# First norm of the first tile ahead of the waits for constants, second tile's rows loaded in the first projection, weight conversions spread over the first delta rule, in a two-layer hybrid decoder on eight cores

## The chip, the cores and the metric

One Trainium2 chip, all 8 cores. Every core runs the same program on its own data: one of 8 prompt sequences and 16 of 128 sample sequences. The metric is the device time in microseconds (us) of the slowest core; lower is better.

## The reference, cut to what matters

A step of two layers on a prompt of 2048 tokens (16 learned meta tokens are put ahead of it) and on samples of 8 tokens with saved state. Model width is 1024.

```python
for i in range(DEPTH):                       # DEPTH = 2
    h = rmsnorm(x, norm_mix[i])
    if i % 2 == 0: m, c, S = gdn_mixer(h, ...)   # gated delta rule
    else:          m, pbuf = pool_mixer(h, ...)  # windows 2/4/8/16
    x = x + m
    h = rmsnorm(x, norm_ffn[i])
    f, fbuf = conv_ffn(h, ...)               # up, conv of width 3, gate, down
    x = x + f
y = rmsnorm(x, norm_final)

def gdn_mixer(h, conv_prev, S0, w_in, ...):
    proj = einsum('bld,de->ble', h, w_in)    # q, k, v, gate z, beta and decay logits
    qkv_c = silu(causal_dwconv(conv_prev, qkv, conv_w))   # width 4
    ...                                      # l2norm of q, k; decay g; chunked delta rule
    o, S = gated_delta_rule(q, k, v, g, beta, S0, chunk)
    return einsum('ble,ed->bld', rmsnorm(o) * silu(z), w_out), conv_new, S
```

## The kernel before, in words

**Tiles and stages.** A core's 2064 prompt rows and 128 sample rows are cut into six tiles, k = 0 to 5. Tile 0 has 272 rows (a chunk of 16 and two of 128), the others 384. A tile goes through P (the norm, then the input projection, its convolution and gates), the delta rule, O (output projection), U0 and D0 (first ConvFFN, up and down), M (pooling mixer), U1 and D1 (second ConvFFN), and the final norm. Activations lie transposed: 128 features on the partitions, rows along the free dimension. The rows of a tile stand in `xT`, the normed bf16 copy in `U`.

**Programs of the engines.** Five hand-ordered streams (`tensor`, `scalar`, `vector`, `gpsimd`, `sync`) are tied by semaphores. Each engine runs its own stream strictly in order. At the start the order is: constants; `*_load(0, s)` for 17 slots (squares of tile 0 on GpSimd and ScalarE, their sum on TensorE, `act_rs`, then eight `dve_norm` on VectorE); `*_proj(0)`; `*_decay(0)`; then the delta rule of tile 0 (`*_chunk`, 172 steps in the order of `first_schedule`) woven with the norm of tile 1 (`*_load(1, s)`, a slot for every ten steps or so); then `*_proj(1)` and its decay; then a loop over the tiles, in which the delta rule of tile k+1 is woven into the stages of tile k.

**Names in the start.** `vecs` holds norm and convolution weights and A_log, one column for each use. `cst` holds the identity, masks and other constants, from which VectorE makes `neg`, `pick` and `idb`. ScalarE makes `nexpA` = exp(A_log), and VectorE negates it. GpSimd fills `ones_m`, `ones_1` and `ones_f`. In the kernel before, GpSimd's first square stands behind waits for `cst`, for `nexpA` and for the masks `msk`.

**Weights.** `w_in` is cut into 16 pieces of 128 x 2048, each two 128-column blocks ("fc") of the projection; a `w_in` piece is 1 MB of f32 in memory and 0.5 MB of bf16 in SBUF. The pieces are used in the order `P_MIXED` = 12, 0 to 7, 13, 8 to 11, 14, 15. All pieces pass through a ring `WS` of seven slots. This text numbers the loads of the ring n = 0, 1, 2, ...: n = 0 to 15 are the projection of tile 0, n = 16 to 31 that of tile 1. Loads 0 to 21 read the f32 weights and cast under way, issued by GpSimd (`pool_weight`, line 773); 0 to 6 are issued at once at the start, and load n + 7 after TensorE has done with load n. Loads from 22 on of the projections read `w16`, a bf16 copy in device memory, issued by SyncE (line 807); the first of them waits until all 17 conversions are done.

**Conversions.** `pool_convert` (line 781) is one DMA, issued by GpSimd, that reads one f32 piece and writes it as bf16 into `w16`. There are 17, for the 16 pieces of `w_in` and the pooling weights. In `pool_chunk` they go out at every fifth step (4, 9, ..., 84) of tile 0's 172 steps. GpSimd has work of its own in steps 12 to 14 (identity), 18 to 20 (q times decay), 24 to 26 (mask), 36 to 38 (`T1`, which waits for ScalarE's step `-li1`), 98 (state of chunk 0, no wait for an earlier chunk), 143 and 149 (states of chunks 1 and 2, each waiting for the chunk ahead). Between 39 and 142 nothing in its stream waits but the halo copy of tile 1's norm.

**Rows.** `sp_rows` issues four DMAs for a tile, two of the eight blocks of 128 features each. SyncE issues tile 0's, then `vecs`, `cst`, then tile 1's, all without a wait. Tile 1's rows are read first by `pool_load(1, 0)` and `act_load(1, 0)`, which stand ahead of the first step of the delta rule in each engine's stream.

Of the kernel before, what the change touches and what calls it, by code (L numbers as in the profile page):

```python
# [183 lines left out]
LOAD_SLOTS = 17  # L184
# [8 lines left out]
RS_PSUM = {"F0": 7, "M": 1, "F1": 7}  # L193
STAGE_X = {"F0": "O", "M": "F0", "F1": "M", "Y": "F1"}
P_MIXED = (12,) + tuple(range(8)) + (13,) + tuple(range(8, 12)) + (14, 15)
P_GATES = (12, 13, 14, 15) + tuple(range(12))
NLEV = {128: 7, 16: 4, 8: 3}
MERGE = ("0", "1")
# [4 lines left out]
W_BASE = {"P": 0, "O": 16, "U0": 20, "D0": 42, "M": 58, "U1": 59, "D1": 81}  # L203
# [158 lines left out]
class Program:  # L362
# [248 lines left out]
    def tensor(self, e):  # L611
        pe, S = Eng(e), self.S
        side = [self.pe_chunk(pe, j) for j in range(NTL)]
        pe.wait_ge(S["iniP"], "ones")
        pe.wait_ge(S["iniD"], "idb")
        for s in range(LOAD_SLOTS):
            self.pe_load(pe, 0, s)
        for _ in self.pe_proj(pe, 0, None):
            pass
        self.pe_decay(pe, 0, 1)  # L620
        self.pe_decay(pe, 0, 2)
        self.pe_decay(pe, 0, 3)
        weave((self.pe_load(pe, 1, s) for s in range(LOAD_SLOTS)), side[0], LOAD_SLOTS, len(self.sched[0]), 0, 0)
        for _ in self.pe_proj(pe, 1, None):
            pass
        self.pe_decay(pe, 1, 1)
        self.pe_decay(pe, 1, 2)
        self.pe_decay(pe, 1, 3)
        for k in range(NTL):
            self.woven(k, "A", itertools.chain(self.pe_pre(pe, k), self.pe_up(pe, k, 0), self.pe_down(pe, k, 0)), side)  # L630
            self.woven(k, "B", self.pe_proj(pe, k + 2, k), side)
            self.woven(k, "C", itertools.chain(self.pe_up(pe, k, 1), self.pe_down(pe, k, 1)), side)

    def scalar(self, e):
        act, S = Eng(e), self.S
        side = [self.act_chunk(act, j) for j in range(NTL)]
        act.wait_ge(S["vec"], 0)
        act.wait_ge(S["iniP"], "ones")
        act.e.activation(out=self.nexpA[:], in_=self.vecs[:, VEC_COLS["alog"]:VEC_COLS["alog"] + 8], func=AF.Exp).then_inc(*S["sg"].mark("expA"))
        for s in range(LOAD_SLOTS):  # L640
            self.act_load(act, 0, s)
        for _ in self.act_proj(act, 0, None):
            pass
        self.act_decay(act, 0, 1)
        self.act_decay(act, 0, 2)
        self.act_decay(act, 0, 3)
        weave((self.act_load(act, 1, s) for s in range(LOAD_SLOTS)), side[0], LOAD_SLOTS, len(self.sched[0]), 0, 0)
        for _ in self.act_proj(act, 1, None):
            pass
        self.act_decay(act, 1, 1)  # L650
        self.act_decay(act, 1, 2)
        self.act_decay(act, 1, 3)
        for k in range(NTL):
            self.woven(k, "A", itertools.chain(self.act_pre(act, k), self.act_up(act, k, 0), self.act_down(act, k, 0)), side)
            self.woven(k, "B", self.act_proj(act, k + 2, k), side)
            self.woven(k, "C", itertools.chain(self.act_up(act, k, 1), self.act_down(act, k, 1)), side)

    def vector(self, e):
        dve, S = Eng(e), self.S
        side = [self.dve_chunk(dve, j) for j in range(NTL)]  # L660
        dve.wait_ge(S["cst"], 0)
        dve.e.tensor_copy(out=self.neg[:], in_=self.cst[:, C_NEG:C_NEG + 256].rearrange("p (a l) -> p a l", a=2))
        dve.e.tensor_copy(out=self.pick[:], in_=self.cst[0:72, C_PICK:C_PICK + 24])
# [3 lines left out]
        dve.wait_ge(S["iniP"], "ones")  # L667
        dve.wait_ge(S["iniD"], "nexpA")
        dve.wait_ge(S["msk"], 0)
        for s in range(LOAD_SLOTS):  # L670
            self.dve_load(dve, 0, s)
        for _ in self.dve_proj(dve, 0, None):
            pass
        self.dve_decay(dve, 0, 1)
        self.dve_decay(dve, 0, 2)
# [12 lines left out]
    def gpsimd(self, e):  # L688
# [8 lines left out]
            e.memset(ap[:], val)  # L697
        e.memset(self.ones_f[:], 1.0).then_inc(*S["iniP"].mark("ones"))
        pool.wait_ge(S["iniP"], "ones")
        pool.wait_ge(S["cst"], 0)  # L700
        pool.wait_ge(S["iniD"], "nexpA")
        pool.wait_ge(S["msk"], 0)
        for s in range(LOAD_SLOTS):
            self.pool_load(pool, 0, s)
        for _ in self.pool_proj(pool, 0, None):
            pass
        self.pool_decay(pool, 0)
        weave((self.pool_load(pool, 1, s) for s in range(LOAD_SLOTS)), side[0], LOAD_SLOTS, len(self.sched[0]), 0, 0)
        for _ in self.pool_proj(pool, 1, None):
# [7 lines left out]
    def sync(self, e):  # L717
        sp, S = Eng(e), self.S
        side = [self.sp_chunk(sp, j) for j in range(NTL)]
        self.sp_rows(sp, 0)  # L720
        e.dma_start(out=self.vecs[:], in_=self.vecs_d).then_inc(*S["vec"].mark(0))
        e.dma_start(out=self.cst[:], in_=self.consts_d).then_inc(*S["cst"].mark(0))
        self.sp_rows(sp, 1)
        for _ in self.sp_proj(sp, 0, None):
            pass
# [1334 lines left out]
    def pool_chunk(self, pool, k):  # L2060
# [4 lines left out]
        tt = pool.e.tensor_tensor  # L2065
        pool.wait_ge(S["zd"], k, "fdx")
        pool.wait_ge(S["silu"], k, "P", 23)
        for step, (part, j, name) in enumerate(self.sched[k]):
            if k == 0 and step % 5 == 4 and step // 5 < 17:
                self.pool_convert(pool, (P_MIXED + (W_BASE["M"],))[step // 5])  # L2070
            kind, c0, L = self.jobs[k][j]
            v, W8 = self.chunk_env(k, j), 8 * L
            X = h3(v["X"][0:L, 0:W8], L)
# [186 lines left out]
```

## Time and profile before

| | us |
|---|---|
| median of 3 runs | 2114.35 (2112.96 to 2169.96) |
| the profiled execution, as timed | 2113.69 |
| its span on core 6, the slowest, first to last instruction | 2112.2 |
| spans of the 8 cores | 2095.3 to 2112.2 |
| PE busy, share of the span | 1769.7 (84%) |
| DVE busy | 1405.3 (67%) |
| ACT busy | 1153.5 (55%) |
| POOL busy | 930.1 (44%) |

PE is TensorE, PEld its weight loads, DVE VectorE, ACT ScalarE, POOL GpSimd, SP SyncE; SPq and POOLq are the DMA queues that SyncE and GpSimd issue to. In the DMA parts of the profile q0 is the software queue (GpSimd's DMAs, the ones that cast), q1 the hardware queue (SyncE's), and the queues called "instruction" bring the engines' own code. A megabyte there is counted at its size on arrival. The granted clock of TensorE is given as a share: 1.00 is 2.4 GHz, 0.50 is 1.2 GHz. "idle before <-releaser" names what ended an engine's idle time; "issue" means that the profile shows nothing that it waited for. All that follows is core 6, unless another is named; the change touches the first 205 us or so of the span.

### The profile page before, as it was taken

What the parts mean: (1) busy time and instruction counts of PE and PEld (TensorE: products, weight loads), DVE (VectorE), ACT (ScalarE), POOL (GpSimd) and SP (SyncE); (2) the same over time, 40 slices, a digit from 0 to 9 for tenths busy, and PEclk for the clock granted to TensorE, in tenths of its full rate; (3) what the DMA queues carried; (4) which work ended last, traced back from release to release, by engine and by line L of the source; (5) the groups of instructions that cost most, each with busy time, mean ns of one, the idle gap of its engine ahead of it and who ended that gap; (6) DMA issues with size and microseconds to landing.
All of it is one profiled execution on the core that took longest, in us unless ns stands there. A gap on an engine that the chain in (4) does not pass through costs nothing.

```text
span 2112.2 us, 46706 instructions; the slowest of 8 cores (2095.3 to 2112.2 us)
## 1 busy us (share of the span) xinstructions
PE 1769.7 (84%) x14974; PEld 1172.1 (55%) x14974; DVE 1405.3 (67%) x2541; ACT 1153.5 (55%) x2467; POOL 930.1 (44%) x1131
## 2 busy tenths in 40 slices
PE   4677877877788988998988988986999959999497
PEld 3554565545655645655645655664565635468285
DVE  3546576677457687667687767677848658567584
ACT  3445575476347477637568537556735525146172
POOL 4622554465435385435274424352423355523532
PEclk9657898999889999999999999999999969999799
DMA  9993998759998959987757779753454456985254
GB/s 186 152 111 110 171 171 133 179 113 190 177 222 188 188 155 190 181 219 197 191 167 200 174 192 206 181 175 118 145 191 158 160 160 219 312 287 187 95 184 141
DMA packets 112395, 373.67 MB, mean 177 GB/s; under 512 B 12816, under 2 KB 14992, under 8 KB 111376
## 3 DMA queue, kind: packets, MB, share of 16 engines
q1 hardware_dynamic: 83968, 272.12, 40.3%
q0 software_dynamic: 28192, 98.56, 33.2%
q8 instruction: 129, 2.11, 0.4%
q14 instruction: 106, 0.87, 0.2%
HBM read 411.39 MB, written 70.90 MB: 228 GB/s over the span
## 4 chain that ended last, share of the span: by engine, by line
PE 55%; DVE 12%; issue 11%; ACT 9%; DMA 7%; POOL 4%; DVEq 0%; SPq 0%; ACTq 0%; POOLq 0%
PE pb L986 25%; PE pb L1396 12%; DVE arena L1097 5%; PE pb L1649 3%; DMA WS<-wts 3%; PE pb L988 2%; PE pb L977 2%; PE pb L879 2%; DMA w<-WS 2%; DVE U L897 1%; PE pb L1809 1%; DVE U L1564 1%; PE pb L1820 1%; ACT arena L1034 1%; ACT arena L1309 1%
## 5 line engine op out<-in xcount | busy, mean ns | idle before, releaser
L986 PE MATMUL pb<-U,WS 128*128 128x386 bf16 (+5 forms) x5376 | 966.4, 320 | 62.9 <-DVE arena L1097 40.7
L1097 DVE SCALAR_TENSOR_TENSOR arena<-pb,vecs_sb,arena 128x384 f32<-128x384 f32 (+3 forms) x1398 | 804.8, 600 | 197.5 <-ACT arena L1309 99.6
L986 PEld LDWEIGHTS pb<-U,WS 128*128 128x128 bf16 x5376 | 512.6, 100 | 343.2 <-issue 114.9
L1309 ACT ACTIVATE arena<-pb,vecs_sb 128x384 f32<-128x384 f32 (+2 forms) x528 | 345.3, 659 | 247.8 <-PE pb L986 217.9
L1373 POOL TENSOR_TENSOR arena<-arena 128x384 bf16<-128x384 f32 (+2 forms) x264 | 241.6, 915 | 433.3 <-ACT arena L1323 377.7
L1396 PE MATMUL pb<-arena,WS 128*128 128x384 bf16 (+1 forms) x2112 | 380.0, 323 | 10.7 <-POOL arena L1373 4.8
L1916 ACT ACTIVATE arena<-pb 128x256 bf16<-128x256 f32 (+1 forms) x447 | 178.0, 421 | 235.1 <-PE pb L1827 86.5
L1396 PEld LDWEIGHTS pb<-arena,WS 128*128 128x128 bf16 x2112 | 196.3, 99 | 112.4 <-issue 16.0
L773 POOL DMA_DIRECT2D WS<-wts x182 | 105.5, 581 | 239.9 <-DVE arena L1097 73.2
L860 POOL TENSOR_TENSOR sqF<-xT 128x384 bf16<-128x384 f32 (+1 forms) x120 | 101.1, 844 | 239.1 <-DVE xT L1432 167.2
L868 ACT ACTIVATE sqF<-xT 128x384 bf16<-128x384 f32 (+1 forms) x120 | 60.0, 503 | 211.1 <-DVE xT L1432 118.2
L988 PE MATMUL pb<-U,WS 128*128 128x128 bf16 x896 | 165.4, 232 | 0.0
L1432 DVE TENSOR_TENSOR xT<-pb,xT 128x384 f32<-128x384 f32 (+1 forms) x96 | 51.6, 537 | 151.7 <-PE pb L1396 151.5
L2016 DVE TENSOR_TENSOR arena<-pb,msk 128x256 bf16<-128x256 f32 x230 | 94.2, 423 | 76.9 <-PE pb L1809 74.4
L1323 ACT ACTIVATE arena<-arena 128x384 f32<-128x384 f32 (+2 forms) x264 | 132.7, 503 | 2.2 <-DVE arena L1097 1.7
L947 POOL TENSOR_TENSOR arena<-arena 128x384 f32<-128x384 f32 (+1 forms) x90 | 86.6, 965 | 78.6 <-DVE arena L1097 71.3
L1505 POOL TENSOR_TENSOR arena<-arena 128x384 f32<-128x384 f32 (+19 forms) x128 | 102.4, 831 | 22.9 <-DVE arena L1534 19.4
L879 PE MATMUL pb<-sqF,ones_m 128*128 128x384 bf16 (+1 forms) x240 | 67.6, 343 | 42.7 <-POOL sqF L860 34.6
L1019 ACT ACTIVATE arena<-arena 128x384 bf16<-128x384 f32 (+2 forms) x144 | 70.9, 493 | 46.5 <-POOL arena L947 34.6
L988 PEld LDWEIGHTS pb<-U,WS 128*128 128x128 bf16 x896 | 93.8, 105 | 0.5
L1034 ACT ACTIVATE arena<-pb,vecs_sb 128x384 f32<-128x384 f32 (+2 forms) x144 | 82.0, 569 | 11.1 <-PE pb L986 8.8
L977 PE MATMUL pb<-U,WS 128*128 128x384 bf16 (+1 forms) x384 | 70.6, 332 | 11.3 <-DVE arena L1097 7.4
(217 smaller groups left out, 2261.9 us busy)
## 6 DMA issues: line engine op xcount, KB each, us to landing
WS<-w SPq DMA_DIRECT2D x264, 512.0 KB, 4.6
WS<-wts POOLq DMA_DIRECT2D x120, 512.0 KB, 10.1
WS<-w SPq DMA_DIRECT2D x130, 352.0 KB, 3.8
w<-WS SPq DMA_DIRECT2D x48, 512.0 KB, 8.2
WS<-wts POOLq DMA_DIRECT2D x62, 352.0 KB, 7.6
w<-WS SPq DMA_DIRECT2D x32, 352.0 KB, 6.5
w<-wts POOLq DMA_DIRECT2D x17, 512.0 KB, 20.6
xT<-xin SPq DMA_DIRECT2D x20, 384.0 KB, 9.8
```

Source lines behind the costliest of these rows:

```text
L773: pool.e.dma_start(out=self.WS[:, n % NW, 0:c], in_=self.wts[W_BASE[stage] + i, :, 0:c]).then_inc(*self.S["wp%d" % (n % NW)].mark(n))
L879: pe.e.matmul(pb[:, 0:n], lhsT=self.ones_m[:], rhs=self.sqF[:, dc, 0:n], start=(dc == 0), stop=(dc == 7)).then_inc(*S["nm"].mark(k, sg, dc))
L977: i = pe.e.matmul(pb[:, 0:n], lhsT=w[:, kc, c0:c0 + 128], rhs=xn[:, kc, 3:n + 3], start=(kc == 0), stop=(kc == 7))
L986: i = pe.e.matmul(pb[:, 0:nP + H], lhsT=w, rhs=xn[:, 0:nP + H], start=(kc == 0), stop=(kc == 7), skip_group_check=st.last)
L988: i = pe.e.matmul(groups(pb, nP + H, 16, H)[:, :, H:], lhsT=w, rhs=S8(xn[:, nP + H:nP + H + 128]), start=False, stop=(kc == 7), skip_group ...
L1034: act.e.activation(out=acc, in_=pb[:, 3:3 + st.wide(3)], func=AF.Copy, scale=self.vcol("gcw", 72 + fc)).then_inc(*S["aff"].mark(k, "P", fc))
L1097: return dve.e.scalar_tensor_tensor(out=acc, in0=pb[:, tap:tap + n], scalar=w, in1=acc, op0=ALU.mult, op1=ALU.add)
L1309: act.e.activation(out=self.acc(k, sg, s), in_=pb[:, 2:2 + st.wide(2)], func=AF.Identity, bias=self.vcol(fcb, fc), scale=self.vcol(fcw, 2 ...
L1323: act.e.activation(out=self.gate(k, sg, i), in_=self.acc(k, sg, 2 * i), func=AF.Silu).then_inc(*S["silu"].mark(k, sg, i))
L1373: ins = pool.e.tensor_tensor(out=h[:, 0:st.nP], in0=sa[:, 0:st.nP], in1=acc[:, 0:st.nP], op=ALU.mult)
L1396: ins = pe.e.matmul(pb[:, 0:n], lhsT=w[:, j, :], rhs=b["hT"][:, i, 0:n], start=(i == 0), stop=(i == 21))
L1916: cp = lambda out, in_, sc=1.0: act.e.activation(out=out, in_=in_, func=AF.Copy, scale=sc)
```

## The change

It has four parts.

1. The squares, sum, row factor and norm of tile 0 come ahead of the waits for constants on ScalarE, VectorE and GpSimd. VectorE also does eight slots of the projection (fc 24, 25 and 0 to 5) before it waits for `cst` and makes its constants; GpSimd waits for them after the projection; TensorE waits for `idb` after the projection.
2. `vecs` is issued first on SyncE, ahead of tile 0's rows; then the rows, then `cst`.
3. Tile 1's rows are issued when TensorE has finished fc 18 of tile 0's projection, the first half of load n = 11 (`P_ROWS` = 18, the 23rd of 32 blocks).
4. The conversions go out at every eighth step instead of every fifth (`pace` = 172 // 20 = 8), so at steps 7, 15, ..., 135.

```diff
+P_ROWS = 2 * P_MIXED[11]
@@ tensor
-        pe.wait_ge(S["iniD"], "idb")
         for s in range(LOAD_SLOTS):
             self.pe_load(pe, 0, s)
         for _ in self.pe_proj(pe, 0, None):
             pass
+        pe.wait_ge(S["iniD"], "idb")
@@ scalar
+        for s in range(LOAD_SLOTS):
+            self.act_load(act, 0, s)
         act.wait_ge(S["vec"], 0)
         act.wait_ge(S["iniP"], "ones")
         act.e.activation(out=self.nexpA[:], ...)
-        for s in range(LOAD_SLOTS):
-            self.act_load(act, 0, s)
@@ vector
+        dve.wait_ge(S["vec"], 0)
+        for s in range(LOAD_SLOTS):
+            self.dve_load(dve, 0, s)
+        main = self.dve_proj(dve, 0, None)
+        for _ in range(8):
+            next(main)
         dve.wait_ge(S["cst"], 0)
...
-        for s in range(LOAD_SLOTS):
-            self.dve_load(dve, 0, s)
-        for _ in self.dve_proj(dve, 0, None):
+        for _ in main:
             pass
@@ gpsimd
         pool.wait_ge(S["iniP"], "ones")
-        pool.wait_ge(S["cst"], 0)
-        pool.wait_ge(S["iniD"], "nexpA")
-        pool.wait_ge(S["msk"], 0)
         for s in range(LOAD_SLOTS):
             self.pool_load(pool, 0, s)
         for _ in self.pool_proj(pool, 0, None):
             pass
+        pool.wait_ge(S["cst"], 0)
+        pool.wait_ge(S["iniD"], "nexpA")
+        pool.wait_ge(S["msk"], 0)
@@ sync
+        e.dma_start(out=self.vecs[:], in_=self.vecs_d).then_inc(*S["vec"].mark(0))
         self.sp_rows(sp, 0)
-        e.dma_start(out=self.vecs[:], in_=self.vecs_d).then_inc(*S["vec"].mark(0))
         e.dma_start(out=self.cst[:], in_=self.consts_d).then_inc(*S["cst"].mark(0))
+        sp.wait_ge(S["up"], 0, "P", P_ROWS)
         self.sp_rows(sp, 1)
@@ pool_chunk
+        pace = len(self.sched[k]) // 20
         for step, (part, j, name) in enumerate(self.sched[k]):
-            if k == 0 and step % 5 == 4 and step // 5 < 17:
-                self.pool_convert(pool, (P_MIXED + (W_BASE["M"],))[step // 5])
+            if k == 0 and step % pace == pace - 1 and step // pace < 17:
+                self.pool_convert(pool, (P_MIXED + (W_BASE["M"],))[step // pace])
```

## Rows read from the trace of the kernel before

**Rows 1.** The timeline, 0 to 30: start, duration, engine, line, idle before.

```profile
17.99 1.28 ACT L639 ACT_TABLE_LOAD   x1 [17.99 <-DMA vecs_sb<-vecs]
22.75 0.29 DVE L662 CAST neg<-cst 128x256 bf16<-128x256 f32 x1 [22.75 <-DMA cst<-consts]
23.61 2.43 POOL L860 TENSOR_TENSOR sqF<-xT 128x272 bf16<-128x272 f32 x4 [14.50 <-DVE nexpA L666]
27.92 3.39 DVE L897 SCALAR_TENSOR_TENSOR U<-xT,vecs_sb,rsP 128x272 bf16<-128x272 f32 x8 [4.58 <-ACT rsP L891]
28.57 5.08 PE L977 MATMUL pb<-U,WS 128*128 128x272 bf16 x16 [1.77 <-DVE U L897]
```

**Rows 2.** The timeline of TensorE, 55 to 75: the end of the first projection.

```profile
55.29 3.12 PE L986 MATMUL pb<-U,WS 128*128 128x275 bf16 x24 [0.32 <-DVE arena L1097]
60.04 2.05 PE L986 MATMUL pb<-U,WS 128*128 128x275 bf16 x16 [1.63 <-DMA WS<-wts]
68.74 2.03 PE L977 MATMUL pb<-U,WS 128*128 128x272 bf16 x16 [1.20 <-DMA WS<-wts]
```

**Rows 3.** The chain that ended last, 55 to 80: its longest piece.

```profile
55.99 12.51 DMA WS<-wts
```

**Rows 4.** Tile WS, issues between 1 and 7: the first seven loads.

```profile
DMA to landing us min/median/max: 11.3/23.4/33.6
```

**Rows 5.** DMA issues up to 75: count, size, median from issue to landing.

```profile
xT<-xin SPq DMA_DIRECT2D x4, 384.0 KB, 27.8
xT<-xin SPq DMA_DIRECT2D x4, 272.0 KB, 5.6
```

**Rows 6.** DMA queues in 20 to 30: packets, MB, share of 16 engines.

```profile
q1 hardware_dynamic: 339, 0.94, 33.9%
q0 software_dynamic: 336, 1.22, 69.9%
```

**Rows 7.** DMA queue q0 in 50 to 60, then in 100 to 110.

```profile
q0 software_dynamic: 464, 1.66, 102.6%
...
q0 software_dynamic: 68, 1.11, 100.7%
```

**Rows 8.** The timeline from 79 to 119, GpSimd and ScalarE.

```profile
80.06 1.04 POOL L781 DMA_DIRECT2D w<-wts  x2
80.34 0.53 ACT L868 ACTIVATE sqF<-xT 128x384 bf16<-128x384 f32 x1
...
97.42 0.54 POOL L781 DMA_DIRECT2D w<-wts  x1
...
113.15 0.54 POOL L781 DMA_DIRECT2D w<-wts  x1
...
113.83 4.36 POOL L781 DMA_DIRECT2D w<-wts  x9
```

**Rows 9.** The DMA queue of SyncE, from 70 on.

```profile
166.56 39.74 SPq L807 DMA_DIRECT2D WS<-w  x10
```

**Rows 10.** TensorE from 86 to 215: all idle times ended by "issue".

```profile
119.33 0.22 PE L1827 MATMUL pb<-idb,xT 16*16 16x8 bf16 x3 [0.51 <-issue]
133.52 0.61 PE L1809 MATMUL pb<-arena 128*128 128x64 bf16 x8 [5.43 <-issue]
147.40 1.01 PE L1820 MATMUL pb<-arena 128*128 128x64 bf16 x16 [3.60 <-issue]
161.90 0.29 PE L1856 MATMUL pb<-S,arena 128*128 128x128 bf16 x1 [3.24 <-issue]
```

**Rows 11.** Windows: busy time and count by engine, clock, DMA share, GB/s.

```profile
56.00:60.00 4.00, 2.41 (x20) 1.59 (x17) 2.89 (x7) 4.00 (x13) 3.77 (x8) 1.00 1.02 176
76.00:80.00 4.00, 0.51 (x3) 0.20 (x2) 0.36 (x2) 0.85 (x6) 2.54 (x11) 0.50 1.06 174
...
133.50:143.80 10.30, 10.27 (x116) 7.39 (x116) 5.29 (x11) 4.28 (x11) 0.00 (x0) 0.50 0.96 108
```

**Rows 12.** TensorE at the start of the second projection.

```profile
184.45 21.46 PE L986 MATMUL pb<-U,WS 128*128 128x387 bf16 x128
```

## The prediction, made before the changed kernel was run

> **What bounds the kernel now.** I read the start in the order of time, then its end, and only then the DMA queues, since an early start is worth only what arrives at the far end of the stage. The first view shows the waits that the change removes: VectorE sits until `cst` lands at 22.75, GpSimd's squares start at 23.61 and the projection at 28.57 [rows 1]. Tile 0's rows had landed long before (5.6 us after issue) [rows 5]. So some 14 us of waiting looks removable.
>
> The end of the stage says otherwise. TensorE waits for weights before load 12 (at 60.04) and before load 15 (at 68.74) [rows 2], and the chain runs through load 15's own DMA: issued at 55.99, landed 12.51 us later, at 68.50 [rows 3]. The DMA engines are full from the start: of the seven loads issued by 7 us, the first took 11.3 us and the seventh 33.6 [rows 4], which puts the seventh (n = 6, issued near 6) at 39.5. From there nine more landed by 68.5, 29.0 / 9 = 3.22 us each. The queue gives the same pace: 464 packets and 1.66 MB in 10 us [rows 7], so 0.524 MB takes 3.16 us and some 147 packets. The stage ends when 16 cast loads and all that shares the engines with them have passed.
>
> The second half of the affected stretch, the delta rule of tile 0, runs from 80 to 180. The seventeen conversions keep the DMA engines full in it: 1.11 MB in 10 us [rows 7] is 4.72 us for each 0.524 MB, 17 x 4.72 = 80 us, and SyncE's wait for the last of them ends at 166.56 [rows 9]. TensorE has three idle times there with nothing that it waited for, 5.43 + 3.60 + 3.24 = 12.3 us [rows 10], and 116 matmuls lie between two of them [rows 11]. With a weight load to each matmul that is about 232 instructions, a fixed stretch of code: I read them as waits for the engine's own code, behind conversions. After 166.56 there is none up to 215.
>
> **Part by part.** All sums are made against the profiled execution, 2113.69 us, 1.5 more than its span and 0.7 under the median shown.
>
> **The first norm.** Squares can start when rows and `ones` are there, near 10 us instead of 23.61; the path from there to the first matmul is 28.57 - 23.61 = 5.0 us [rows 1], so the projection could start near 15. The instructions moved are the same in number. A second table load on ScalarE, should squares and logarithm need different ones, costs 1.28 us [rows 1]. None of this reaches the end: the first load lands at 14.1 [rows 4], the others at the pace of the queue. VectorE's new wait for `cst` after eight slots has taps of fc 6 and later queued behind it; `cst` landed at 22.75 and now has tile 1's rows no longer in competition, while fc 5 is in load 3, which lands after it. TensorE's wait for `idb` and GpSimd's three waits after the projection find their semaphores up some 40 us earlier. Cost of all these: nothing, hidden by the weights' DMA; without that cover it would be a gain of up to 13 us.
>
> **`vecs` first.** Its DMA and the rows change places on one queue. Both are needed by 15 us, and `vecs` is the smaller. Hidden as well.
>
> **Tile 1's rows late.** This is the part that can move the end. 4 x 384 KB [rows 5] = 1.57 MB leave the first 40 us. The hardware queue's 0.94 MB took 33.9% of 10 us [rows 6], so 3.6 us a MB: 5.7 us of DMA time. Load 6 lands at 39.5 - 5.7 = 33.8, load 11 at 33.8 + 5 x 3.22 = 49.9, and TensorE, now waiting for every load, finishes fc 18 a half of 2.05 us later [rows 2], at 51. Load 15 would land at 33.8 + 9 x 3.22 = 62.8. But now the rows are issued, and share the engines with loads 12 to 15. In 20 to 30 the two queues moved 339 and 336 packets [rows 6]: packet for packet. The rows have 1.57 MB / (0.94 MB / 339) = 567 packets at most, 512 if each is 3 KB; loads 12 to 15 have (62.8 - 51) x 46.4 = 548 before load 15 is down, fewer by the 1 to 2 us of issue. So 80 to 100% of the rows still pass ahead of load 15's last packet, and it lands at 67.4 to 68.5, against 68.5. The gain is 0 to 1.1 us; I take 0.6. Were the rows to yield altogether it would be 5.7; were the sharing worse than even for the weights it is nothing, since the rows' bytes were ahead of load 15 before as well.
>
> The Trainium skill (DMA: Bandwidth & Descriptors, "Queues, rings and completion order") has each DMA engine go round robin between queue rows, packet by packet. The 339 against 336 packets agree [rows 6]. It speaks against this part: the rows are let in while four loads that end the stage are still queued, and by the rule the four are stretched; the sum by it is the one above.
>
> SyncE waits for fc 18 with nothing behind it that is due: its next issue is load 22. The rows' readers are GpSimd's and ScalarE's first squares of tile 1, ahead of the whole delta rule; ScalarE reaches its own at 80.34 [rows 8]. Rows issued at 51 to 53 have 27 us. Under seven queued loads they took 27.8 at the median [rows 5], with tile 0's rows, `vecs` and `cst` ahead of them in the same queue; now they are alone in it, and 18 us is the even share. Cost nothing, and at most 1 us if they took as long as before.
>
> **Conversions at every eighth step.** Steps 7, 15, 23 and 31 lie ahead of GpSimd's wait for `T1` at steps 36 to 38, and the other thirteen behind it. Nothing in GpSimd's stream waits between 39 and 142, so they are not spread: before, seven go out from 80 to 97.42 and ten at 113.15 to 118, nine of them in 4.36 us [rows 8]; now four, and thirteen from 113. Counting back from 166, the conversions began at 86; four keep the engines busy to 105, and then there are 8 us with none. The remaining thirteen take 13 x 4.72 = 61 us from 113, to 175 instead of 166. Load 22 follows and lands near 180. TensorE uses it as the seventh of the second projection, after some 80 of the 128 matmuls that start at 184.45 [rows 12], near 184.45 + 21.46 x 80 / 128 = 197.9. Margin 18 us: no cost. Without it every microsecond counts, as the projection has no other way on.
>
> The code waits: they fell at 119, 133.5, 147 and 162 [rows 10], so each fetch took about 14 us under conversions. The three long ones are asked for at 119 or later, with the queue as full as before, and stay. The one asked for before the 119.33 stop now falls into the empty 8 us: its 0.51 goes. The next after 161.9 is not needed until the second projection. I take -0.5; ends -12.3 (if a fetch depends on the number queued) and +4 (one more such stop, the mean of the three, 12.3 / 3).
>
> Sum: 2113.7 - 0.6 - 0.5 = 2112.6, rounded to **2112**. A measurement of this kernel tells about 2% (42 us) from no change, so this is no change.
>
> By the Trainium skill (Runtime: NRT & Kernel Launch, "Instruction fetch mechanics") crossing a block of 256 instructions is mostly hidden. The spacing of 232 agrees and the 12.3 us do not, so the row decides. By the rule the whole second half would be indifferent to the conversions, 0 instead of -0.5.
>
> **Rivals.**
>
> A. *The rows yield.* If the hardware queue gets little beside four queued loads, load 15 lands near 62.8: 2113.7 - 5.7 - 0.5 = 2107.5. For it: the software queue took 69.9% of the engines against 33.9% [rows 6]. Against: equal packets. Chance 0.12.
>
> B. *Code fetches depend on how many conversions are queued, and the eighth-step rhythm leaves fewer.* This needs GpSimd to be held between steps 39 and 135, which its stream does not show. All three stops gone: 2113.7 - 12.3 - 0.6 = 2101. Chance 0.07.
>
> C. *TensorE's clock, the slower side.* In the first projection TensorE would do 2.05 us of work in every 3.22 from load 1 on. In 76 to 80, after little work, it was granted 0.50 [rows 11]; in 56 to 60 it was busy 2.41 of 4 us, 60%, and kept 1.00 [rows 11], and 2.05 / 3.22 is 64%. If it ran at 0.50 all through, a load costs at most 4.1 us, more than the 3.22 of its DMA, and the stage ends near 15 + 16 x 4.1 = 80.6 instead of 70.8: +9.8, 2123. It decides from 3.22 us a load, so only if the lower clock holds for most of the stage. Chance 0.05.
>
> D. *A new stop, slower too:* one more code wait in the tail of the conversions (+4) or rows late at ScalarE (+1): 2118. Chance 0.08.
>
> E. The conversions end after 198 and hold the second projection. That takes (198 - 113) / 13 = 6.5 us each, against 4.72. Chance 0.02, no bound on the price.
>
> **Chances.** Forecast 0.66 (2107 to 2117), the rest as above. The range takes in A, B and D and the edge of C: 2101 to 2122. Faster by over 2% needs 2072, slower 2156; none of the cases but E comes near: 0.01, 0.97, 0.02.
>
> **What would show it.** Squares of tile 0 near 10 and the first matmul near 15, then TensorE waiting for WS before nearly every load; load 15 within 1.5 us of 68.5; four conversions up to 97, thirteen in one go near 113; load 22 issued near 175; three stops of 3 to 5 us with "issue" between 125 and 165; the second projection starting at 179 to 181. It is wrong if load 15 lands by 65, if the thirteen go out singly, if the stops change by more than 4 us in sum, or if a gain or loss arises behind the second projection, where I expect none.

## The result, and the profile after

| | before | after |
|---|---|---|
| median of 11 runs, us | 2115.39 (2111.63 to 2262.6) | 2111.09 (2105.44 to 2256.79) |
| ratio of the undisturbed runs | | 0.9965, 95% [0.995, 0.998] |
| profiled execution, us | 2113.69 | 2109.07 |
| mean span of the 8 cores | 2104.8 | 2099.9 |

The ratio is 7.4 us less, with an interval of 4 to 11. The medians of the table take in disturbed runs that the ratio leaves out, so they stand closer together than it does. This is within the 2% that were called no change, but some seven times what was forecast to be gained (1.1 us), and it is there: the interval leaves out 1. The mean span of the profiled executions gained 4.9 us, which lies in the same interval.

The head of the page of the changed kernel (its slowest core is 3), with busy time, share of the span and instructions of each engine: the work is the same as before, to some us.

```profile
span 2107.5 us, 46708 instructions; the slowest of 8 cores (2090.1 to 2107.5 us)
PE 1765.4 (84%) x14974; PEld 1170.9 (56%) x14974; DVE 1404.3 (67%) x2541; ACT 1153.7 (55%) x2467; POOL 928.4 (44%) x1131
```

Single cores of one execution differ by 17 us in their span, so the stages are read here as means over the 8 cores, each mark taken from the timeline of TensorE or SyncE on its core. "Logits" are the matmuls that end a projection (L1107 before, L1113 after).

| mean of 8 cores, us | before | after | difference |
|---|---|---|---|
| first matmul of projection 0 | 29.69 | 23.74 | -5.95 |
| logits of projection 0 | 71.28 | 68.52 | -2.76 |
| first matmul of projection 1 | 179.63 | 175.43 | -4.20 |
| load 22 issued | 167.64 | 174.74 | +7.10 |
| logits of projection 1 | 224.27 | 219.69 | -4.58 |
| whole span | 2104.8 | 2099.9 | -4.9 |
| TensorE's stops marked "issue", 84 to 200, sum | 9.79 | 9.04 | -0.75 |

So 2.8 us come from the first projection, 1.4 from the delta rule (108.35 to 106.91), 0.4 from the second projection; behind it nothing is gained or lost. Counting off TensorE's matmuls, the changed kernel leads by 4.7 to 5.3 us on the mean of the cores at every point from 600 to the end. Single cores lie from 12 us behind to 16 ahead, so only the mean tells.

**The start.** The timeline of core 3, 0 to 25, the counterpart of [rows 1].

```profile
1.06 0.38 SPq L725 DMA_DIRECT2D vecs_sb<-vecs  x1
1.50 1.95 SPq L828 DMA_DIRECT2D xT<-xin  x4
6.06 0.43 ACT L874 ACTIVATE sqF<-xT 128x272 bf16<-128x272 f32 x1
10.95 0.43 ACT L874 ACTIVATE sqF<-xT 128x272 bf16<-128x272 f32 x1 [1.48 <-DMA xT<-xin]
19.29 0.43 ACT L874 ACTIVATE sqF<-xT 128x272 bf16<-128x272 f32 x1 [7.91 <-DMA xT<-xin]
21.85 3.39 DVE L903 SCALAR_TENSOR_TENSOR U<-xT,vecs_sb,rsP 128x272 bf16<-128x272 f32 x8 [21.85 <-ACT rsP L897]
22.51 5.08 PE L983 MATMUL pb<-U,WS 128*128 128x272 bf16 x16 [1.77 <-DVE U L903]
```

The waits for constants are gone, and ScalarE's first square starts at 6.06. But its last one waits 7.91 us for rows of tile 0, until 19.29, and the norm follows as before: projection at 22.51 instead of 28.57 [rows 1].

**The end of the first projection.** TensorE on core 3, 60 to 70, the counterpart of [rows 2].

```profile
62.78 2.02 PE L983 MATMUL pb<-U,WS 128*128 128x272 bf16 x16 [1.94 <-DVE arena L1103]
67.27 2.02 PE L983 MATMUL pb<-U,WS 128*128 128x272 bf16 x16 [2.47 <-DMA WS<-wts]
69.13 0.75 PE L1113 MATMUL pb<-wba_sb,U 128*128 128x16 bf16 x24
```

The last load is still what TensorE waits for, at 67.27 here, where core 6 had 68.74 [rows 2]. On the mean of the 8 cores load 15 lands at 65.9 (64.95 to 67.03) instead of 69.0.

**The queues there.** The DMA part of core 6, first for 50 to 60, then 60 to 70 (queue, packets, MB, share of 16 engines). Tile 1's rows were issued at 54.71.

```profile
q0 software_dynamic: 433, 1.57, 98.5%
q1 hardware_dynamic: 22, 0.07, 3.4%
...
q0 software_dynamic: 333, 1.22, 69.3%
q1 hardware_dynamic: 328, 0.91, 34.5%
```

The even sharing of [rows 6] is there again, 333 packets against 328. But in the 5.3 us between the issue and 60 the rows got 22 packets, where even sharing at some 33 packets a us on each side would have given 175. Their first packet starts 3.5 to 4.1 us after the issue on the eight cores. Load 22, issued on the same queue when the software queue is empty, has its first packet after 0.9 to 1.4 us.

**The conversions.** GpSimd's and SyncE's queues on core 3, 90 to 185, the counterpart of [rows 8] and [rows 9].

```profile
94.36 0.54 POOL L787 DMA_DIRECT2D w<-wts  x1
111.67 0.54 POOL L787 DMA_DIRECT2D w<-wts  x1
112.34 3.36 POOL L787 DMA_DIRECT2D w<-wts  x7
117.57 2.46 POOL L787 DMA_DIRECT2D w<-wts  x5
176.14 6.79 SPq L813 DMA_DIRECT2D WS<-w  x2
```

Four conversions up to 94.36 and thirteen from 111.67 to 120. From 105 to 112 the software queue moved one packet. Load 22 goes out when the last has landed.

**The stops.** TensorE on core 3, idle times with nothing that it waited for, 84 to 200, the counterpart of [rows 10].

```profile
130.65 0.61 PE L1815 MATMUL pb<-arena 128*128 128x64 bf16 x8 [4.46 <-issue]
144.53 1.01 PE L1826 MATMUL pb<-arena 128*128 128x64 bf16 x16 [3.60 <-issue]
159.06 0.29 PE L1862 MATMUL pb<-S,arena 128*128 128x128 bf16 x1 [2.96 <-issue]
```

The first of [rows 10], near 119, is gone on all eight cores; before, six had it. The three others stand on six cores; core 4 has two of them and core 1 has one.

The page of the changed kernel has a line for the queue that brings TensorE's code (packets, MB, share of 16 engines):

```profile
q8 instruction: 129, 2.11, 0.4%
```

That is 16 KB a packet. TensorE has 14,974 matmuls and as many weight loads, and divided by 129 packets this is 232 instructions, the prediction's spacing, so the queue is TensorE's. On core 3 its packets ahead of the three stops' ends start at 128.0, 142.3 and 156.8 and take 1.4, 1.0 and 1.1 us, and TensorE goes on 1.2 to 1.3 us after the end of each. The stops are waits for code: the packet itself is short, but it comes late.

### The profile page after: what moved, and what is told of

Its sections match the earlier page's. It is cut to its first block, busy times and chain, and to the rows that moved or that the text cites. A ratio compares the mean times of both kernels' runs of the same rounds, so it can differ in the third digit from the quotient of the medians.

```text
span 2107.5 us, 46708 instructions; the slowest of 8 cores (2090.1 to 2107.5 us)
## 1 busy us (share of the span) xinstructions
PE 1765.4 (84%) x14974; PEld 1170.9 (56%) x14974; DVE 1404.3 (67%) x2541; ACT 1153.7 (55%) x2467; POOL 928.4 (44%) x1131
## 4 chain that ended last, share of the span: by engine, by line
PE 56%; DVE 11%; issue 11%; ACT 9%; DMA 8%; POOL 4%; DVEq 0%; ACTq 0%; SPq 0%; POOLq 0%
PE pb L992 26%; PE pb L1402 12%; DVE arena L1103 4%; DMA WS<-wts 3%; PE pb L1655 3%; PE pb L994 2%; PE pb L983 2%; DMA w<-WS 2%; PE pb L885 2%; DVE U L903 1%; DVE U L1570 1%; PE pb L1815 1%; PE pb L1826 1%; ACT arena L1315 1%; DVE xT L1553 1%
## 5 line engine op out<-in xcount | busy, mean ns | idle before, releaser
L983 PE MATMUL pb<-U,WS 128*128 128x384 bf16 (+1 forms) x384 | 71.2, 335 | 13.6 <-DVE arena L1103 8.5
## 6 DMA issues: line engine op xcount, KB each, us to landing
xT<-xin SPq DMA_DIRECT2D x20, 384.0 KB, 12.6
```

Source lines behind the costliest of these rows:

```text
L983: i = pe.e.matmul(pb[:, 0:n], lhsT=w[:, kc, c0:c0 + 128], rhs=xn[:, kc, 3:n + 3], start=(kc == 0), stop=(kc == 7))
```

## Experiments

Twelve kernels, in three groups, each group timed on one chip together with the kernel before. Marks are means over 8 cores of the one profiled execution: first matmul, logits 0, start of projection 1, logits 1, sum of the stops. Ratios are to the kernel before on the same chip. The marks of "before" and "after" are those of the section above; the kernel before was not profiled on the three chips.

| | first | logits 0 | proj. 1 | logits 1 | stops | ratio |
|---|---|---|---|---|---|---|
| before | 29.69 | 71.28 | 179.63 | 224.27 | 9.79 | |
| after | 23.74 | 68.52 | 175.43 | 219.69 | 9.04 | 0.9965 [0.995, 0.998] |
| rows_only | 29.94 | 74.89 | 185.25 | 229.80 | 12.07 | 1.0021 [1.0006, 1.0037] |
| norm_only | 25.09 | 71.43 | 181.19 | 225.40 | 11.03 | 0.9994 [0.9981, 1.0006] |
| pace_only | 29.12 | 71.74 | 175.12 | 220.03 | 4.33 | 0.9985 [0.9971, 1.0] |
| rows_at_30 | 23.72 | 66.25 | 173.80 | 217.62 | 10.49 | 0.9958 [0.9943, 0.9973] |
| no_conv | 24.16 | 70.30 | 169.02 | 215.53 | 0.00 | one run |
| conv_small | 24.73 | 70.44 | 172.81 | 219.09 | 2.02 | none |
| conv_gated | 24.34 | 70.52 | 177.98 | 224.01 | 9.97 | 0.9984 [0.9964, 1.0003] |
| rows_first | 20.90 | 71.22 | 176.09 | 222.47 | 6.95 | 0.9988 [0.9973, 1.0003] |
| change_again | 24.04 | 68.35 | 175.17 | 219.45 | 8.29 | 0.9966 [0.9953, 0.9979] |
| change_pace5 | 23.92 | 68.91 | 178.09 | 222.28 | 10.51 | 0.9978 [0.9966, 0.999] |
| rows30_half | 24.41 | 65.96 | 166.42 | 210.74 | 2.04 | 0.9939 [0.9926, 0.9953] |
| rows30_quarter | 23.89 | 66.11 | 167.98 | 212.36 | 1.17 | 0.9943 [0.993, 0.9956] |

The second chip (no_conv to rows_first) was slower as a whole: the kernel before had a median of 2127.47 there. So the four of it are compared among themselves. Their projection 1 takes 46.0 to 46.5 us, where all other kernels here have 43.8 to 44.9.

### One part at a time

**rows_only**: tile 1's rows late, nothing else.

```diff
         e.dma_start(out=self.cst[:], ...)   # the kernel before
+        sp.wait_ge(S["up"], 0, "P", P_ROWS)
         self.sp_rows(sp, 1)
```

> Only tile 1's rows are issued late (after fc 18); the rest as before. Marks, means over 8 cores, before and after the whole change: first projection done (first matmul of the decay logits) at 71.3 and 68.5 us, second projection starts at 179.6 and 175.4. Theory (the rows leave the stretch before load 15, and a part of their packets passes behind it): TensorE starts at 29.7 as before and does a load in some 2.5 us, so it ends no earlier than 29.7 + 16 x 2.5 = 69.7; first projection done at 69.7 to 70, second projection at 178, whole kernel -1.5 us. Rival (the early norm alone makes the gain): 71.3, 179.6, no change.

Measured: slower, against the expectation, and 3.6 us later at the logits (3.2 against pace_only, which has the same start and ran on the same chip). The windows of core 5, 30 to 40, show why (stretch, length, busy time and instructions of PE, PEld, DVE, ACT and POOL, clock, DMA share, GB/s). First the kernel before:

```profile
30.00:35.00 5.00, 4.87 (x20) 2.54 (x20) 1.82 (x5) 2.08 (x3) 0.47 (x1) 1.00 1.03 215
35.00:40.00 5.00, 5.00 (x37) 3.80 (x36) 2.92 (x7) 3.00 (x8) 1.03 (x3) 1.00 1.04 190
```

Then with the rows late:

```profile
30.00:35.00 5.00, 4.81 (x17) 2.14 (x18) 2.88 (x8) 1.67 (x2) 0.00 (x0) 1.00 0.68 122
35.00:40.00 5.00, 5.00 (x43) 4.05 (x41) 2.82 (x6) 3.59 (x10) 1.38 (x3) 1.00 0.32 52
```

Without the rows the seven loads are through by 34.6, and load 7 goes out only when TensorE has done with load 0. GpSimd issues it at 35.59, held 7.99 us by TensorE:

```profile
35.59 0.60 POOL L775 DMA_DIRECT2D WS<-wts  x1 [7.99 <-PE pb L979]
```

The DMA engines stand two thirds idle for 5 us, and what was saved in bytes ahead of the weights is lost as empty time; the rows then come on top, in competition with loads 12 to 15. The early norm is what closes this hole: in the changed kernel the share of DMA on core 5 is 1.07 and 1.04 in the same two windows.

**norm_only**: the first norm early, the rows at the start and the conversions at every fifth step.

```diff
-        sp.wait_ge(S["up"], 0, "P", P_ROWS)
...
-        pace = len(self.sched[k]) // 20
+        pace = 5
```

> Only the early norm with vecs first; tile 1's rows issued at the start behind cst, conversions at every fifth step. Theory: load 15 lands when all bytes ahead of it have passed, which are the same as before, so the first projection is done at 71.0 to 71.3 and the second starts at 179.5, whole kernel 0. Rival (TensorE's late start cost time too): first projection done at 69.5 or earlier, whole kernel -2 us or more.

Measured: first matmul 4.6 us earlier, logits 71.43 against 71.28, ratio 1 within its interval. The early start alone is hidden by the weights' DMA, as predicted. The waits of TensorE on core 3, 15 to 75 (who waits for whom: us in total, times, longest):

```profile
PE pb L991 <- DMA WS<-wts: 7.0, 6, 1.4
PE pb L982 <- DMA WS<-wts: 2.7, 2, 2.3
```

9.7 us of waits for weights, where the same two lines of the kernel before on core 3 are

```profile
PE pb L986 <- DMA WS<-wts: 1.8, 2, 1.0
PE pb L977 <- DMA WS<-wts: 1.6, 1, 1.6
```

The lead is spent in them. In the changed kernel they have 4.0 and 2.5.

**pace_only**: the conversions at every eighth step in the kernel before.

```diff
-            if k == 0 and step % 5 == 4 and step // 5 < 17:
-                self.pool_convert(pool, (P_MIXED + (W_BASE["M"],))[step // 5])
+            if k == 0 and step % 8 == 7 and step // 8 < 17:
+                self.pool_convert(pool, (P_MIXED + (W_BASE["M"],))[step // 8])
```

> Only the conversions at every eighth step. Theory: the first projection is done at 71.3; the code wait near 120 goes, the three later ones stay; the second projection starts 1.4 us earlier than before, at 178.2; load 22 is issued 8 us later, near 175; whole kernel -1.4 us. Rival (the conversions' later end costs time in the second projection): second projection takes longer than before's 44.6 us from its start to its decay logits.

Measured: stops 4.33 instead of 9.79, and the stretch from logits 0 to projection 1 (the delta stretch from here on) is 103.4 instead of 108.35, far more than the half microsecond that the prediction gave the pace. The ratio, 0.9985 [0.9971, 1.0], is 3 us, with an interval from 6 to nothing. On core 6, 84 to 200, two stops are left:

```profile
128.31 0.61 PE L1809 MATMUL pb<-arena 128*128 128x64 bf16 x8 [0.55 <-issue]
156.42 0.29 PE L1856 MATMUL pb<-S,arena 128*128 128x128 bf16 x1 [3.79 <-issue]
```

**change_again** and **change_pace5**: the changed kernel, and the same with `pace = 5`, side by side.

> The change, unaltered, on this chip beside the next three, whose marks and times are read against it: first projection done near 69, stops 9 to 10 us in sum, second projection near 176; whole kernel 0.35% under the kernel before.

> The change with the conversions at every fifth step again. Theory (the empty stretch of the DMA engines near 105 to 112 spares TensorE one code wait, and later stops shift a little): the first projection is done at the same time, the delta rule takes 1.5 to 3 us longer, all of it in the sum of the stops; whole kernel +2 us against the change. Rival (the pace does nothing): equal marks.

Measured: 0.9966 and 0.9978, the logits of projection 1 at 219.45 and 222.28, stops 8.29 and 10.51. The first repeats the result on another chip. The pace is worth 2.4 us in the delta stretch (106.8 against 109.2) of these two executions; the intervals of the ratios overlap, so for the whole time its worth is not shown. In the stretch it is: the four kernels of the table with conversions at every fifth step (before, rows_only, norm_only, change_pace5) have 108.4 to 110.4 us, mean 109.4, and the five at every eighth with the same conversions (after, pace_only, rows_at_30, rows_first, change_again) 103.4 to 107.5, mean 105.9. They differ in their other parts, but the two groups don't overlap.

### When the rows go out

**rows_first**: `vecs` behind tile 0's rows again, the rest as in the change.

```diff
-        e.dma_start(out=self.vecs[:], ...)
         self.sp_rows(sp, 0)
+        e.dma_start(out=self.vecs[:], ...)
```

> The whole change, but tile 0's rows are issued ahead of vecs again. Theory (the last quarter of the rows landed at 18 to 22 us because its issue came after the first weight load's): all four quarters land by 15, the first matmul of the projection comes at 18 instead of 23.7; TensorE then waits for every load from load 1 on, and the projection's end moves by less than 1 us, to 68 to 69.5, as the loads' bytes set it. Rival: the 5 us reach the end, first projection done at 65 or earlier.

Measured: the first matmul at 20.90, where 18 was expected, against 24.2 to 24.7 in its three neighbours; the logits no earlier (71.22 against 70.3 to 70.5). The landing of tile 0's rows explains the start: the last quarter takes 13.6 us from issue to landing on the mean of 8 cores here and 17.5 in the changed kernel, where `vecs` in front moves its issue from 2.56 to 2.98, just behind the first weight load's at 2.83. That costs 3 us of start and nothing of the end.

**rows_at_30**: the rows after the last load of the projection instead of load 11.

```diff
-P_ROWS = 2 * P_MIXED[11]
+P_ROWS = 2 * P_MIXED[15]
```

> The whole change, but tile 1's rows are issued after fc 30, the first half of load 15. Theory: nothing shares the engines with loads 12 to 15, load 15 lands near 63 to 64, first projection done at 65 to 66; the rows then land 12 to 18 us after their issue at 65, that is 77 to 83, and ScalarE's first square of tile 1, due near 76, may wait for its first quarter, which lands near 70; whole kernel -2 us against the change. Rival (TensorE and VectorE, not the weights, now set the pace of the first projection): done at 68 as with the change.

Measured: logits 66.25, another 2.3 us earlier. On core 5 the rows go out at 65.95 and their quarters land after 10.3 to 29.8 us. Now ScalarE does wait for the last quarter, 11.45 us until 97.24 on this core. It costs nothing that the marks show: the delta stretch less its stops is 97.1 us, the shortest of all, and projection 1 starts at 173.80. The ratio is 0.9958; its interval overlaps that of the change. With all the rows' bytes behind the weights the logits gain 5.0 us on the kernel before, near the 5.7 of the prediction's rival A.

### What the stops are

**no_conv**: the 16 conversions of `w_in` left out. Only the one of the pooling weights stays, issued at 78.7 and landed 13.4 us later; every later load of projection weights from device memory reads that piece, so these projections compute with other numbers.

```diff
+        if stage == "P":
+            p = W_BASE["M"]
@@ pool_chunk
-                self.pool_convert(pool, (P_MIXED + (W_BASE["M"],))[step // pace])
+                step < pace and self.pool_convert(pool, W_BASE["M"])
```

> The whole change, but the 16 conversions of the input projection's pieces are left out (only the pooling weights are converted, at the first step), and the projections of tiles 1 to 5 read that one converted piece instead, so the weights they multiply with are not the right ones; the number and size of transfers into the ring is the same. Theory (TensorE's stops without a named cause are fetches of its code behind conversions): no stop of 0.5 us or more between 100 and 165, the delta rule takes 9 us less (the stops of the change sum to 9.0 on the mean of 8 cores), 98 us from the first projection's end to the second's start instead of 106.9. Rival (the stops come from something else in that code): they stay near 9 us.

Measured: not one stop, on any of the 8 cores, and a stretch of 98.7 us. The window of core 3, same columns as above, has the engines' DMA at 1%:

```profile
100.00:165.00 65.00, 47.02 (x607) 36.77 (x605) 33.65 (x77) 29.22 (x84) 10.36 (x7) 0.61 0.01 2
```

**conv_gated**: each conversion from step 39 on first waits for the TensorE step of its place in the order, so that they are not issued in one go (steps named `ms` are left out of this).

```diff
+                if step > 38 and name != "ms":
+                    pool.wait_ge(S["cpe"], k, part, j, name)
                 self.pool_convert(pool, (P_MIXED + (W_BASE["M"],))[step // pace])
```

> The whole change, but from step 39 on GpSimd waits before each conversion until TensorE has reached the same step, so that the 13 are really spread from 110 to 155. Theory (a fetch is slow as soon as one conversion is under way): the conversions still fill the engines from 112 on, the stops stay at 9 us in sum, the second projection starts at 175, no change in the whole. Rival (the number of queued conversions counts): stops of 2 us or less each, second projection near 168, whole kernel -7 us.

Measured: on core 5 four of the thirteen stand in the timeline as

```profile
112.97 0.54 POOL L787 DMA_DIRECT2D w<-wts  x1
119.41 0.49 POOL L787 DMA_DIRECT2D w<-wts  x1 [3.74 <-PE pb L1833]
133.71 0.49 POOL L787 DMA_DIRECT2D w<-wts  x1 [6.55 <-PE pb L1833]
152.18 0.49 POOL L787 DMA_DIRECT2D w<-wts  x1 [3.30 <-PE pb L1826]
```

and the stops of the same core are

```profile
132.09 0.61 PE L1815 MATMUL pb<-arena 128*128 128x64 bf16 x8 [4.73 <-issue]
146.24 1.01 PE L1826 MATMUL pb<-arena 128*128 128x64 bf16 x16 [3.88 <-issue]
160.60 0.29 PE L1862 MATMUL pb<-S,arena 128*128 128x128 bf16 x1 [2.96 <-issue]
```

the ones of the changed kernel (130.01, 144.43 and 158.84 on this core), each some 2 us later and as long. But the queue isn't down to one conversion, since they are issued faster than they pass; those issued between 120 and 130 land after 21.5 us at the median:

```profile
w<-wts POOLq DMA_DIRECT2D x3, 512.0 KB, 21.5
```

When the code packets ahead of the three stops' ends start, 5, 6 and 5 conversions have been issued and not landed, against 11, 8 and 5 in the changed kernel. Between 5 and 11 the number makes no difference; one alone was not tried.

**conv_small**: each conversion in four DMAs of 512 columns. SyncE waits for the last of the four of the last piece.

```diff
-        pool.e.dma_start(out=self.w16[p], in_=self.wts[p])...
+        for q in range(4):
+            c = slice(q * 512, q * 512 + 512)
+            pool.e.dma_start(out=self.w16[p, :, c], in_=self.wts[p, :, c])...
```

> The whole change, each conversion cut into four DMAs of 512 columns (2 KB read, 1 KB written per row) instead of one contiguous one. Theory (a code fetch waits behind large packets, of 16 KB and more each): with small packets a fetch takes some 3 us, the stops go as without conversions, the second projection starts near 168 unless the conversions are now so slow that they pass 195; whole kernel -7 us against the change. Rival (a fetch waits for the share of the bandwidth or the number of queued packets): stops as with the change or longer.

Measured: stops 2.02 us, a stretch of 102.4 instead of the 107.5 of conv_gated on the same chip. The same megabyte in 10 us is now in other packets. The DMA packets of core 5, 120 to 130, and its software queue, in the changed kernel:

```profile
DMA packets 65, 1.07 MB, mean 107 GB/s; under 512 B 32, under 2 KB 32, under 8 KB 32
q0 software_dynamic: 64, 1.05, 95.3%
```

and here:

```profile
DMA packets 1247, 1.15 MB, mean 115 GB/s; under 512 B 141, under 2 KB 1246, under 8 KB 1246
q0 software_dynamic: 1246, 1.13, 102.2%
```

The packets under 512 B are writes of 4 bytes. Without them and the one packet of code, the changed kernel has 32 packets for 1.05 MB, 32 KB each on arrival, and here it is 1105 of 1 KB. A packet of 32 KB holds its DMA engine for 4.7 us on the mean, one of 1 KB for 0.15. Projection 1 took 46.3 us here, but so it did in all four kernels of this chip, no_conv among them, so that isn't a cost of late conversions. The kernel has no ratio.

### Both together

**rows30_half** and **rows30_quarter**: the rows after load 15 and the conversions in two DMAs of 1024 columns, or in four of 512.

```diff
-P_ROWS = 2 * P_MIXED[11]
+P_ROWS = 2 * P_MIXED[15]
...
+        for q in range(2):
+            c = slice(q * 1024, q * 1024 + 1024)
+            pool.e.dma_start(out=self.w16[p, :, c], in_=self.wts[p, :, c])...
```

> The change with tile 1's rows after fc 30 and each conversion in two DMAs of 1024 columns (4 KB read, 2 KB written per row). Theory: the rows give -2.3 us at the end of the first projection, the smaller packets bring the stops from 9 to about 2 to 4 us; the conversions end near 178, load 22 lands 10 us ahead of its use; whole kernel -6 us against the change. Rival (issuing twice as many DMAs delays GpSimd, or the conversions run over): no gain or a loss.

> The same with four DMAs of 512 columns for each conversion. Theory: stops 2 us in sum as without the late rows, but load 22 is issued at 180 or later and the second projection takes 2 us longer, so the whole is no better than with halves: -4 us against the change. Rival: the stops alone count, -8 us.

Measured: medians 2103.92 and 2104.59 us against 2116.8 of the kernel before on the same chip, the lowest ratios of all, with intervals that reach to the lower end of change_again's (0.9953). Both beat the kernel before, and the first is the best version found, by 12.9 us in the medians. On core 1 of the first, 84 to 200, the stops left are

```profile
125.20 0.61 PE L1817 MATMUL pb<-arena 128*128 128x64 bf16 x8 [1.99 <-issue]
150.31 0.23 PE L1864 MATMUL pb<-S,arena 128*128 128x128 bf16 x1 [1.32 <-issue]
```

with 511 packets of 2 KB in 120 to 130 on that core, each holding its engine for 0.31 us. Between halves and quarters no difference is shown. Against change_again the first is some 5.7 us better by the ratios, where 6 was expected.

The logits of projection 1 come 8.7 us before those of change_again, but the mean span is only 4.7 us shorter (2096.4 against 2101.1). By the same count of matmuls the lead is 8 to 9 us until 1100 and 5 from 1300 on. The loss is that of cores 0 and 1 alone: they fall back by 14 and 13 us between 1100 and 1300, and the six others keep a mean lead of 10.5. Core 0 from 1160 to 1180, first change_again, then rows30_half (columns as above; the third number from the end is the granted clock):

```profile
1160.00:1180.00 20.00, 19.96 (x176) 12.42 (x175) 17.34 (x33) 14.50 (x32) 7.51 (x9) 1.00 0.82 218
1160.00:1180.00 20.00, 20.00 (x149) 11.78 (x148) 15.66 (x29) 12.43 (x27) 7.16 (x8) 0.81 0.76 193
```

From 1100 to 1240 the two cores were granted 0.81 and the six others 0.99 to 1.00, and in rows30_quarter cores 0 and 1 had 0.99 and 1.00. The edit touches nothing there, so this loss belongs to the one execution. In rows30_quarter the lead shrinks from 7 us at 200 to 4 at 700 instead; that was not followed.

## Why the prediction was right, and where its sizes were off

The forecast was 2112 with no change; the median is 2111.09, and the gain is 7.4 us with an interval of 4 to 11, so the direction holds and the gain is under 2%. Step by step:

- **The first projection is bound by the weights' DMA: right.** norm_only starts it 4.6 us earlier and ends it at the same time; [rows 2] and [rows 3] said so.
- **The first matmul near 15: wrong, 23.7.** The step that failed took the median landing of tile 0's rows, 5.6 us [rows 5], where the norm needs the last quarter. That one took 12.6 us on the mean of 8 cores before, hidden behind the wait for `cst`, and 17.5 now with `vecs` in front. rows_first shows that it costs the end nothing.
- **TensorE waiting for nearly every load: partly.** Having started 9 us later than thought it waits for four on core 3.
- **Load 15 at 67.4 to 68.5, a gain of 0.6: mis-sized.** It landed at 65.9 on the mean, outside the 1.5 us around 68.5, and on core 4 at 64.95, which is the prediction's sign of being wrong; 2.8 us were gained at the logits. The mechanism is the one named, even packets, but the share was wrong. The rows go out at 52 to 55 instead of 51, their first packet starts some 4 us after that, and so 0.91, 0.68, 0.81, 0.77, 0.73, 0.80, 0.93 and 0.81 MB of their 1.57 pass behind 66 us on cores 0 to 7, where 0 to 20% had been put. The mean is 51%, and 51% of the 5.7 us of DMA time is 2.9. rows_at_30, with all of it behind, gains 5.0.
- **The parts priced one by one: a gap in the reasoning.** Nothing in the text said that the late rows need the early norm. Alone they cost 3.6 us at the logits, because seven slots are too few to keep the DMA engines fed until TensorE starts at 29.7. The interval of the ratio agrees in sign. The bound "worse than even for the weights it is nothing" counts bytes and leaves out time in which the engines stand empty. It held for the whole change and fails where this part stands alone.
- **Rows' readers not held, load 22 not late, VectorE's constants and the clock: right.** ScalarE's first square of tile 1 is at 78.86 on core 3 without a wait; load 22 at 174.7 against 175 predicted; the granted clock reads 1.00 until the end of the projection. One thing in the sum of rival C is too low: the first load's 16 matmuls take 5.08 us in both kernels (22.51 above and [rows 1]), although 1.00 stands in those rows too, and not at most 4.1; the last load's take 2.02.
- **Four conversions, then thirteen in one go near 113, the engines empty from 105: right**, as is the stop near 119 that vanishes. The three that remain do so on six cores of eight.
- **Worth of that, 0.5: mis-sized, 1.4** between the two profiled executions, 2.4 between change_again and change_pace5, 3.5 between the means of the four kernels at every fifth step and the five at every eighth. The second projection starts at 177.78 on core 6, where 179 to 181 was forecast. Which of the three later stops shrinks differs from execution to execution; five kernels with the same conversions at every eighth step had sums of 9.0, 8.3, 10.5, 7.0 and 4.3. What the runs do show: delta stretch less stops is 97.1 to 99.1 us in twelve of the fourteen kernels (100.4 and 100.7 in the two with four DMAs a piece), so the stops explain most of what differs in the stretch.
- **Rival D** (a new stop) did not come. **Rival B** needed fewer queued conversions, and the change leaves up to 12; that their number doesn't matter is shown by conv_gated between 5 and 11, not below. Rival A describes rows_at_30, not the change.

The second place where the Trainium skill was weighed (Runtime: NRT & Kernel Launch, "Instruction fetch mechanics": crossing a block is mostly hidden) comes out split. Without conversions, no_conv agrees, with 0.00 us of stops. Under them the runs decide against it, with 4 to 12 us.

The thirteen other kernels have 248 stops on their cores, and in every one a packet of TensorE's code ends 0.6 to 1.6 us before TensorE goes on. What makes these packets late is shown by the size of the conversions' packets: 32 KB gives 4 to 12 us of stops, 2 KB 2.0, 1 KB 1.2 to 2.0, at the same share of the DMA engines. A code packet itself takes 1.2 us in the changed kernel and 1.1 in no_conv, so the delay lies ahead of it. From one stop to the next the code packets come 13.9 to 14.9 us apart in the changed kernel, some three times the 4.7 us of a 32 KB packet. By the Trainium skill (DMA: Bandwidth & Descriptors, "Queues, rings and completion order") a DMA engine drains a whole packet of one queue before it turns to the next; the numbers go that way. That a code packet waits for about three such turns is argued from the spacing, and no run shows it.

**Open:** why the later stops differ by a factor of two in the same code, what the three turns are, whether a single conversion in flight would delay a fetch as much, and why the stretch less its stops is some 2 us longer with four DMAs a piece (GpSimd issues 68 of them instead of 17, at some 0.5 us each).

## What to carry to other kernels

A transfer moved back in time gains only the share of its bytes that passes behind the last load that is waited for, so place it behind that load, not a few loads ahead; and see first what keeps the queue full once it is gone. Take the latest quarter of a landing, not the median, when all of it is needed. Bulk copies in the background delay an engine's code fetches by the size of their packets; here packets of 1 or 2 KB instead of 32 KB took away most of the stops, and two DMAs a piece did as well as four. And before a loss is put down to an edit, see on which cores it fell and what clock they were granted.

## What the runs showed of the hardware

- A conversion of a contiguous piece, f32 to bf16 within device memory, moves in packets of 32 KB on arrival, each of which holds its DMA engine for 4.7 us. Sliced by columns into two or four DMAs it has packets of 2 KB (0.31 us) or 1 KB (0.15 us). The rate is the same, 1.05 to 1.13 MB in 10 us, so the smaller ones cost no throughput.
- While 32 KB packets run, TensorE's code comes in 16 KB packets 13.9 to 14.9 us apart, and TensorE stands still for 0.2 to 6.8 us at a time.
- A DMA of the hardware queue has its first packet 0.9 to 1.4 us after its issue when the software queue is empty (load 22) and 3.5 to 4.1 us after it when that queue is full (tile 1's rows). After that the two share evenly, 328 packets to 333.
